# The opening of a two-block network: order of loads, four-quadrant modulation products, other chunk homes

### Which function is being tuned?

```python
def hybrid_layer(x, c, w_ada, b_ada, w_in, b_in, ...):      # first block, S = D = 1024, float32
    mod = (c @ w_ada + b_ada)[:, None, :]                    # 1 x 3072
    shift, scale, gate = jnp.split(mod, 3, axis=-1)
    h = (_layer_norm(x) * (1.0 + scale) + shift).astype(x.dtype)
    p = h @ w_in + b_in
    ...
    filters = implicit_filters(S, filt_w1, ..., filt_freq)
    ...
    res = DEEPNORM_ALPHA * x + (gate * out)
    return _layer_norm(res) * ln_g + ln_b

def implicit_filters(L, w1, b1, w2, b2, w3, b3, w4, freq):
    h = jnp.sin(freq * (_hyena_pos_features(L) @ w1 + b1))   # "network" layers 0, 1, 2
    h = jnp.sin(freq * (h @ w2 + b2))
    h = jnp.sin(freq * (h @ w3 + b3))
    h = h @ w4
    ...
```

### Which lines change?

- The loads of x are issued first on SyncE's queue, and the w_ada chunks wait until half of x has landed. The clearing of `rows` and `wf` moves from GpSimd to VectorE.
- Chunks 0 and 1 of w_ada go to slots 1 and 2, chunks 2 and 3 to slots 3 and 4, so that chunks 4 and 5 (slots 1 and 2) can be loaded after `modulation(0)` and no longer after `modulation(1)`.
- A modulation product is taken in four column quadrants of TensorE, 256 columns each, with c repeated 32 times as the stationary operand (`cond`), rather than in two places of 512 columns with one column of c. One copy takes the result, and 4 instead of 16 small products turn it into columns.
- The gate's bias is added by GpSimd after the product instead of by a product of TensorE, and the gate row is stored in four pieces.
- On VectorE, four statistics run ahead of the first network layer and four behind it; on TensorE and ScalarE networks, columns and roundings stand in another order. The gate product (`modulation(2)`) stands between the halves of `project(0)`. Both weight roundings come before the second half's columns, and ScalarE's decays are put between the roundings of h.

```diff
-    wada = [K.at(place, KT, 512) for place in (SLOT[3], SLOT[4], SLOT[1], SLOT[2], SLOT[1], SLOT[2])]
+    wada = [K.at(place, KT, 512) for place in (SLOT[1], SLOT[2], SLOT[3], SLOT[4], SLOT[1], SLOT[2])]
...
+            load_x(0)
             sp.dma_start(ident, io["ident"]).then_inc(row1_in, 16)
             sp.dma_start(posT[0:66, :], io["posT"]).then_inc(small_in, 16)
+            load_x(1)
             sp.wait_ge(zero_ready, 1)
...
-            for i in range(4):
-                sp.dma_start(xr[i // 2]...).then_inc(x_in[i], 16)
+            load_x(2)
+            load_x(3)
...
+            load_w(0)
+            load_w(1)
             sp.dma_start(delta, bcast_rows(io["deltas"])).then_inc(decay_in, 16)
             sp.dma_start(tcol, io["times"]).then_inc(decay_in, 16)
-            load_w(0)
-            load_w(1)
+            for q in range(4):
+                sp.dma_start(gate_bias[32 * q:32 * q + 32, :], bcast_rows(io["b_ada"][0, ...], 32)).then_inc(bias_in, 16)
...
         def _(pool):
-            nc.gpsimd.memset(rows[:, :, :], 0.0)
-            nc.gpsimd.memset(wf[:, :, :], 0.0).then_inc(zero_ready, 1)
...
+            pool.wait_ge(x_in[1], 16)
             for i in range(4):
                 load_chunk(i)
...
+            pool.wait_ge(mod_done, 1)
+            load_chunk(4)
+            load_chunk(5)
             rest(0)
             rest(1)
-            pool.wait_ge(mod_done, 4)
-            load_chunk(4)
-            load_chunk(5)
+            pool.wait_ge(bias_in, 64)
+            pool.wait_ge(mod_taken, 3)
+            nc.gpsimd.tensor_tensor(gate_row, gate_row, gate_bias, ALU.add).then_inc(gate_sum, 1)
...
             def modulation(pair):
...
-                if pair == 2:
-                    pe.wait_ge(modT_ready, 1)
-                    pe.wait_ge(bias_in, 16)
-                    for e in range(2):
-                        nc.tensor.matmul(PS[64 * e:64 * e + 1, 2 + e, :], one[0:1, 0:1], gate_bias[...], start=True, stop=False)
                 for k in range(KT):
-                    for e, i in enumerate(chunks):
-                        last = nc.tensor.matmul(PS[64 * e:64 * e + 1, 2 + e, :], cols2[:, 39 + k:40 + k], wada[i][:, k, :], ...)
+                    for q in range(4):
+                        last = nc.tensor.matmul(PS[32 * q:32 * q + 32, 2, 0:256], cond[:, k, :], wada[2 * pair + q // 2][:, k, q % 2 * 256:q % 2 * 256 + 256], ...)
...
+            def modulation_columns():
+                pe.wait_ge(mod_taken, 2)
+                for c in range(4):
+                    last = nc.tensor.matmul(PS[:, 3, 4 * c:4 * c + 4], mod[:, c * P:(c + 1) * P], ident[:, 0:P:32], start=True, stop=True)
+                last.then_inc(col_done, 1)
...
-            pe.wait_ge(rows_ready, 1)
             network(0)
-            network(1)
-            modulation(0)
-            x_columns(0, 8)
+            x_columns(0, 3)
             pe.wait_ge(row0_in, 16 * 3)
             nc.tensor.transpose(PS[:, 7, 0:128], rows[:, 0, :], ident).then_inc(rows_tr, 1)
+            network(1)
+            x_columns(3, 8)
+            pe.wait_ge(rows_ready, 1)
+            modulation(0)
+            x_columns(8, 11)
             network(2)
             modulation(1)
-            x_columns(8, 11)
...
-            x_columns(11, 16)
-            project(0)
+            x_columns(11, 13)
+            modulation_columns()
+            x_columns(13, 16)
+            project(0, halves=(0,))
             modulation(2)
+            project(0, halves=(1,))
...
         def _(act):
+            deviations(0)
             network(0)
-            deviations(0)
-            modulation_rows(0)
-            for n in range(4):
-                take_columns(n)
-            network(1)
-            for n in range(4, 8):
+            for n in range(3):
                 take_columns(n)
             round_weights(0)
+            round_weights(1)
+            for n in range(3, 8):
+                take_columns(n)
             deviations(1)
+            modulation_rows(0)
+            network(1)
+            for n in range(8, 11):
+                take_columns(n)
             modulation_rows(1)
-            for n in range(8, 16):
+            for n in range(11, 16):
                 take_columns(n)
             network(2)
-            round_weights(1)
-            round_h(0)
-            round_h(1)
-            decays(0, 0)
-            decays(0, 1)
+            for n in range(8):
+                round_h(n)
+                if n % 2:
+                    decays(0, n // 2)
+            modulation_rows(2)
             take_projection(0)
...
         def _(dve):
-            nc.vector.memset(one, 1.0)
+            nc.vector.memset(rows[:, :, :], 0.0)
+            nc.vector.memset(wf[:, :, :], 0.0).then_inc(zero_ready, 1)
+            for i in range(4):
+                statistics(i)
+            variances(0)
             dve.wait_ge(rows_tr, 1)
...
+            reciprocals(0)
             network(0)
...
+            for i in range(4, NT):
+                statistics(i)
             variances(1)
...
-            reciprocals(1)
-            network(2)
+            network(1, between=1)
...
+            network(2)
-            dve.wait_ge(col_done, 2)
+            dve.wait_ge(col_done, 1)
```

More of the change, by code:

```diff
@@ L246, in front @@
     ident, cols1, cols2, modT, gate = K.at(IDENT, P), K.at(COLS1, N_COLS1), K.at(COLS2, 64), K.at(MODT, 16), K.at(GATE, D)
-    mlpc, hyc, edge, mcol, one = K.at(MLPC, 4), K.at(HYC, 12), K.at(HYC + 12, 12, 2), K.at(MCOL, 1), K.at(ONE, 1)
+    mlpc, hyc, edge, mcol = K.at(MLPC, 4), K.at(HYC, 12), K.at(HYC + 12, 12, 2), K.at(MCOL, 1)
     hT = K.at(HT, KT, S)
-    wada = [K.at(place, KT, 512) for place in (SLOT[3], SLOT[4], SLOT[1], SLOT[2], SLOT[1], SLOT[2])]
+    wada = [K.at(place, KT, 512) for place in (SLOT[1], SLOT[2], SLOT[3], SLOT[4], SLOT[1], SLOT[2])]
     mats = K.at(SLOT[0], 8, 512)
@@ L253, in front @@
     late = K.at(SLOT[5] + 4 * CH, 2, 2, CH)
-    gate_row, gate_bias = K.at(SLOT[5] + 4 * CH, CH), K.at(SLOT[5] + 6 * CH, D)
+    gate_row, gate_bias, cond = K.at(SLOT[5] + 4 * CH, 256), K.at(SLOT[5] + 6 * CH, 256), K.at(SLOT[5] + 6 * CH + 256, KT, 32)
     o = HT_HI
-    mod = K.at(o, D); o += D
+    mod = K.at(o, CH); o += CH
     w4_first, bias_first = K.at(SLOT[5], CH), K.at(SLOT[5] + CH, CH)
@@ L313, in front @@
         var, std, nmr_ready, norm_a = s("var"), s("std"), s("nmr"), s("norm_a")
-        mod_done, mod_taken, col_done, modT_ready, gate_out, hyc_ready = s("mod_done"), s("mod_taken"), s("col"), s("modT"), s("gate_out"), s("hyc")
+        mod_done, mod_taken, col_done, modT_ready, hyc_ready = s("mod_done"), s("mod_taken"), s("col"), s("modT"), s("hyc")
+        gate_sum, gate_out = s("gate_sum"), s("gate_out")
         tr_done, xt_taken, hT_ready, h_hi, h_rest = s("tr"), s("xt"), s("hT"), s("h_hi"), s("h_rest")
@@ L331, in load_matrix, with load_x @@
                 sp.dma_start(mats[:, l, :], io[name][l]).then_inc(mat_in[l], 16)
+            def load_x(i):
+                sp.dma_start(xr[i // 2][:, i % 2 * 2:i % 2 * 2 + 2, :], io["x"][0, 2 * i * P:(2 * i + 2) * P, :].rearrange("(a p) n -> p a n", p=P)).then_inc(x_in[i], 16)
+            load_x(0)
             sp.dma_start(ident, io["ident"]).then_inc(row1_in, 16)
             sp.dma_start(posT[0:66, :], io["posT"]).then_inc(small_in, 16)
+            load_x(1)
             sp.wait_ge(zero_ready, 1)
@@ L340, in _ @@
                     sp.dma_start(wf[HD * d:HD * d + HD, n, HD * d:HD * d + HD], io[name][0]).then_inc(small_in, 16)
-            for i in range(4):
-                sp.dma_start(xr[i // 2][:, i % 2 * 2:i % 2 * 2 + 2, :], io["x"][0, 2 * i * P:(2 * i + 2) * P, :].rearrange("(a p) n -> p a n", p=P)).then_inc(x_in[i], 16)
+            load_x(2)
+            load_x(3)
             sp.dma_start(rows[0:72, 0, :], io["b_in"].rearrange("o (n p) -> (o n) p", p=P)).then_inc(row0_in, 16)
@@ L345, in _ @@
             sp.dma_start(rows[108:120, 0, :], io["conv_b"].rearrange("o (n p) -> (o n) p", p=P)).then_inc(row0_in, 16)
+            load_w(0)
+            load_w(1)
             sp.dma_start(delta, bcast_rows(io["deltas"])).then_inc(decay_in, 16)
             sp.dma_start(tcol, io["times"]).then_inc(decay_in, 16)
-            load_w(0)
-            load_w(1)
+            for q in range(4):
+                sp.dma_start(gate_bias[32 * q:32 * q + 32, :], bcast_rows(io["b_ada"][0, 2 * D + 256 * q:2 * D + 256 * q + 256], 32)).then_inc(bias_in, 16)
             def load_filter(a):
@@ L357, in _ @@
             load_filter(0)
-            sp.wait_ge(fn_sin, 3)
-            sp.dma_start(gate_bias[0:1, :], io["b_ada"][0:1, 2 * D:3 * D]).then_inc(bias_in, 16)
+            sp.wait_ge(fn_arg, 3)
             load_filter(1)
@@ L364, in _ @@
             load_w(2)
-            sp.wait_ge(mod_taken, 6)
-            for e in range(2):
-                sp.dma_start(gate_rows[0:1, e * CH:(e + 1) * CH], gate_row[64 * e:64 * e + 1, :]).then_inc(gate_out, 16)
```

(84 more changed lines are left out.)

### Where does the old version spend its time?

How to read it: one execution, slowest core, us unless ns; L and a number is a source line. 1 busy time by engine, 2 the same in 40 slices (tenths; PEclk the granted TensorE clock), 3 DMA queues, 4 the chain that set the end, 5 groups by cost and what they waited for, 6 DMA issues and landing times. The chain is left out here.

```text
span 2165.1 us, 23548 instructions
## 1 busy us (share of the span) xinstructions
PE 2063.6 (95%) x9579; PEld 1536.3 (71%) x9579; DVE 1069.5 (49%) x1779; ACT 641.8 (30%) x1054; POOL 263.1 (12%) x137
## 2 busy tenths in 40 slices
PE   4798999999999999999999999999999999999997
PEld 1464547688777777777777888677767766789875
DVE  5597979962032332322322322699973335551445
ACT  3623212122223233233333421112224434340332
POOL 1010102112211112111111222000001100040000
PEclk9899999999999999999999999999999999999999
DMA  7312122201311111111111311532021210030100
GB/s 272 131 29 88 36 67 89 91 24 47 114 30 41 30 49 30 40 40 40 32 38 30 108 53 34 185 99 76 25 33 49 63 68 10 11 124 32 58 40 39
DMA packets 128083, 135.26 MB, mean 62 GB/s; under 512 B 14667, under 2 KB 107282, under 8 KB 126937
## 3 DMA queue, kind: packets, MB, share of 16 engines
q1 hardware_dynamic: 122683, 111.58, 16.3%
q0 software_dynamic: 5152, 22.15, 2.7%
q10 hardware_dynamic: 142, 0.03, 0.0%
HBM read 116.77 MB, written 15.80 MB: 61 GB/s over the span
## 5 line engine op out<-in xcount | busy, mean ns | idle before, releaser
L175 PE MATMUL banks<-h_hi,fr_w_rest 128*128 128x512 f32 x1152 | 467.1, 405 | 15.1 <-DVE h_rest L949 8.6
L176 PE MATMUL banks<-h_rest,fr_w_hi 128*128 128x512 f32 x1152 | 452.1, 392 | 0.0
L177 PE MATMUL banks<-h_hi,fr_w_hi 128*128 128x512 f32 x1152 | 451.9, 392 | 0.0
L175 PEld LDWEIGHTS banks<-h_hi,fr_w_rest 128*128 128x128 f32 x1152 | 217.8, 189 | 87.2 <-issue 38.6
L177 PEld LDWEIGHTS banks<-h_hi,fr_w_hi 128*128 128x128 f32 x1152 | 217.7, 189 | 47.7
L176 PEld LDWEIGHTS banks<-h_rest,fr_w_hi 128*128 128x128 f32 x1152 | 218.1, 189 | 42.9 <-issue 1.2
L1544 DVE COPY arena<-banks 128x768 f32<-128x768 f32 (+1 forms) x64 | 52.8, 825 | 371.9 <-PE banks L1305 371.9
L1225 POOL TENSOR_TENSOR fr_w_rest<-arena,fr_w_hi 128x1024 fp32r<-128x1024 f32 x45 | 107.6, 2391 | 529.5 <-ACT fr_w_hi L1388 529.5
L1411 ACT ACTIVATE arena<-banks,arena 128x512 f32<-128x512 f32 x92 | 63.2, 687 | 261.9 <-PE banks L177 261.9
L802 DVE SCALAR_TENSOR_TENSOR arena<-arena 128x1024 f32<-128x1024 f32 (+4 forms) x120 | 131.4, 1095 | 4.1
L413 POOL TENSOR_TENSOR fr_w_rest<-arena,fr_w_hi 128x1024 fp32r<-128x1024 f32 x27 | 69.8, 2584 | 476.5 <-ACT fr_w_hi L670 476.5
(11 more groups left out here) (363 smaller groups left out, 3436.5 us busy)
## 6 DMA issues: line engine op xcount, KB each, us to landing
arena<-in_w_in SPq DMA_DIRECT2D x80, 512.0 KB, 3.8
arena<-in_w_ada POOLq DMA_DIRECT2D x6, 2048.0 KB, 19.6
arena<-in_w_out SPq DMA_DIRECT2D x10, 512.0 KB, 7.7
arena<-in_x SPq DMA_DIRECT2D x4, 1024.0 KB, 19.6
arena<-in_fwd SPq DMA_DIRECT2D x16, 256.0 KB, 3.0
filter_spectra<-arena POOLq DMA_DIRECT2D x2, 2048.0 KB, 7.9
arena<-in_inv SPq DMA_DIRECT2D x16, 256.0 KB, 2.6
arena<-filter_spectra SPq DMA_DIRECT2D x2, 2048.0 KB, 8.3
```

The costliest lines, as they stand in the source:

```text
L175: nc.tensor.matmul(out, ll, rh, start=start, stop=False)
L176: nc.tensor.matmul(out, lh, rl, start=False, stop=False)
L177: return nc.tensor.matmul(out, lh, rh, start=False, stop=stop)
```

### What were the times without the change?

| what | value |
|---|---|
| median of three runs | 2166.55 us (2163.29 to 2166.77) |
| profiled execution, own time | 2166.91 us |
| profiled execution, span | 2165.1 us |
| granted TensorE clock, mean | 0.988 |
| TensorE busy | 2063.6 us (95%) |
| VectorE busy | 1069.5 us (49%) |
| ScalarE busy | 641.8 us (30%) |
| GpSimd busy | 263.1 us (12%) |

### What was expected?

It took the late first product, then VectorE, later TensorE, as the limits. 17 us from the earlier first product and 8 from the gate product, taken as 24, gave 2166.5 - 24 = 2142.5; predicted 2143 us, range 2136 to 2155.

### What happened to the run time?

The edit hardly moved the run time (-0.25%).

The changed kernel takes 2161.96 us (median of nine runs, 2159.11 to 2163.27), the kernel before 2166.55 us beside it: a ratio of 0.9975 with a 95% interval of 0.9965 to 0.9986. It is faster, by 4.6 us, where 24 were forecast. The profiled execution took 2159.11 us, the lowest of the nine, with a span of 2157.3 us at a granted clock of 0.986; the other runs had 0.984 to 0.986.

The account below looks back on a forecast made before the run.

Parts of the forecast that it names:

- x first, so the statistics begin near 5 us: Kernel's opening: with x issued first, VectorE's statistics start from about 5 us, where x had landed at 18.41.
- The third reduction ends near 51 instead of 60, and the first product starts at 57, for 17 us gained: Opening: VectorE's third sine reduction ends near 51 us, TensorE's first large product starts at about 57 instead of 73.93.
- The gate product falls from 13 us to some 4.5, for 8 us gained: TensorE before the second projection tile: chunks loaded earlier and 32 products of half the columns, four at a time.
- Four quadrants work side by side: Modulation products on TensorE: four products run at a time instead of two, so the gate's 32 take some 4.5 us.
- The rival: Quadrants run one after another, adding 6 us to each of three products; with late chunks 2173 us; chance of slower 0.03.
- The rival's price of 0.43 us for a pair: Modulation products on TensorE: the time per pair seen before the change, used for 32 products run one after another.
- The shift lasts to the end: After the filter rows start: VectorE and later TensorE run unchanged work, so the 24 us shift should survive to the end.
- VectorE sets the pace up to 300 us: From the filter rows on: VectorE is the limit, 97.01 of 100 us busy at 200 to 300, later TensorE.

### Why was the prediction wrong?

**The outcome and its main cause.** The change made the kernel 4.6 us faster (2166.55 to 2161.96 us), not 24. The first large product starts at 75.97 us instead of 73.93, because two roundings of w_in were placed early in ScalarE's program, where they waited 6.17 and 8.94 us for tiles that landed only at about 32 and 42 us, and held up column copies, transposes and the second square root behind them. With these two roundings put back alone, the kernel took 2146.88 us and the first product started at 62.17. With the roundings left and the tiles loaded before the second half of x it took 2148.2 us. So about 14 to 15 us of expected gain were lost at this one place.

**x first, so the statistics begin near 5 us.** Right: 5.76 us against 18.41.

**The third reduction ends near 51 instead of 60, and the first product starts at 57, for 17 us gained.** This step failed. The third reduction ended at 71.8 and nothing was gained; 2.0 us were lost. The sum had followed VectorE's chain of statistics and reductions and took ScalarE as ready at each hand-over. It named the one rounding that leaves the end of ScalarE's program and not the place it goes to. These are ScalarE's rows in the profile of before, then that of GpSimd, then how long the two w_in tiles took from issue to landing, with their issues at 15.8 and 18.4 us:

```profile
42.45 2.05 ACT L652 COPY arena<-banks 128x512 f32<-128x512 f32 x4
...
48.68 1.08 ACT L670 CAST fr_w_hi<-arena 128x1024 fp32r<-128x1024 f32 x1
...
69.25 1.03 ACT L670 CAST fr_w_hi<-arena 128x1024 fp32r<-128x1024 f32 x1
...
70.36 2.35 POOL L413 TENSOR_TENSOR fr_w_rest<-arena,fr_w_hi 128x1024 fp32r<-128x1024 f32 x1 [18.18 <-ACT fr_w_hi L670]
```

```profile
L328 SPq DMA_DIRECT2D arena<-in_w_in x2: 2572/9627/16682, 15.8 to 18.4; - x2
DMA to landing us min/median/max: 25.9/26.3/26.8
```

The roundings at 48.68 and 69.25 us waited for nothing, so no row showed a wait. But the tiles had landed only at about 42 and 45 us (issue and time to landing added up), so a rounding placed behind column copies that now start at 24.8 us had to wait. In the changed kernel the tiles are issued at 8.7 and 9.1 us and land at about 32 and 42: earlier by some 10 and 3 us, where the copies moved up by 17.7. The DMA engines move as much between 20 and 40 us in both kernels (383 and 373 GB/s). With the roundings put back, the third reduction ended at 56.2 and the first product came at 62.17: even then 5 us later than forecast. By its timeline two VectorE steps beside GpSimd's remainders account for 4.8 of them: 3.34 us instead of 0.16 ahead of the second reduction, and 2.84 instead of 1.21 for the first remainder of h.

**What else the opening lost.** GpSimd's two remainders fell on a reduction step of VectorE with two inputs from SBUF, which took 6.11 us instead of 1.23. Held back until the reduction was over, with nothing else changed, they gave 4.7 us (2157.26 us). The Trainium skill, in "SBUF — State Buffer" under "Who interferes with whom", says that a VectorE instruction with two SBUF inputs contends with a GpSimd instruction that reads SBUF, and that the port pair which they share is an exclusive lock. The trace agrees: the step is longer by 4.88 us, the two remainders take 4.65, and the step ends 1.1 us after the second of them. The profile of before already had such a row: the first remainder of h took 2.53 us, and the next ones 1.21, while GpSimd formed a remainder of w_in from 70.36 to 72.71.

**The gate product falls from 13 us to some 4.5, for 8 us gained.** Right in mechanism, a little small: 3.66 us without any wait, where the product with its bias and waits took 13.1 in these rows of before, from the last product ahead of it to the first behind it:

```profile
89.24 0.39 PE L177 MATMUL banks<-h_hi,fr_w_hi 128*128 128x512 f32 x1
...
92.59 8.73 PE L486 MATMUL banks<-arena 128*1 128x512 f32 x32
102.72 0.47 PE L175 MATMUL banks<-h_hi,fr_w_rest 128*128 128x512 f32 x1 [1.39 <-ACT arena L641]
...
104.27 1.13 PE L466 MATMUL banks<-arena 64*128 64x512 f32 x4
```

That is 9.5 us. (The forecast took its 17 and 8 us together as 24.) Another 2.0 come from the place between the halves of the first projection tile: the tile's own 48 products took 15.7 us before, with short waits for VectorE, and take 13.7 with the gate product in their midst. From the first large product to the first filter product it is thus 18.73 us instead of 30.34. This is what the measured gain consists of: 11.6 us saved behind the first product, less 2.0 us lost ahead of it, makes 9.6, of which 7.8 reach the end of the profiled run. Making the gate product alone 7.84 us longer cost 7.8 us of time, which shows that it lies on the chain.

**Four quadrants work side by side.** Right. The rival, that they run one after another, was not what happened: 64 instructions took 3.66 us in alternating quadrants and 11.50 us when neighbours shared one. The rival's price of 0.43 us for a pair in the kernel before was low for the gate product, whose 16 pairs took 8.73 us, 0.55 each; for the 32 products one after another it gave 13.8 us, where 11.50 were measured. In the Trainium skill, "TensorEngine Tiling (Array Packing)" says under "Key Properties" that different tiles can load weights and multiply in parallel; these two numbers agree with it.

**The shift lasts to the end.** Right: first products at 75.97, 72.15, 64.51 and 62.17 us went with times of 2161.96, 2157.26, 2148.2 and 2146.88 us (the change as it is; the remainders held back; the tiles loaded earlier; the roundings put back). Between the first and the last that is 13.8 us of start for 15.1 us of time. With the roundings put back, the profiled span was 22.4 us below that of the kernel before, near the 24 forecast. That VectorE sets the pace up to 300 us, as the forecast had it, is less sure: with the roundings put back TensorE was busy 96.5 us of the 100 between 200 and 300, and VectorE 85.7.

**What stays open.** The medians of before and after differ by 4.6 us and the two profiled runs by 7.8 us; the profiled one of after is the fastest of nine. Its time went with the granted clock: 2159.11 to 2160.58 us in the three runs at 0.986, 2161.96 to 2163.27 in the five at 0.984. Why most runs had the lower clock is not known. Of the 9.6 us, 8.8 are left at 320 us and 7.5 at 380, as SyncE's rows show, first of before, then of after:

```profile
323.95 0.43 SPq L380 DMA_DIRECT2D arena<-filter_spectra  x1
...
385.43 11.25 SPq L328 DMA_DIRECT2D arena<-in_w_in  x2
```

```profile
315.11 0.43 SPq L387 DMA_DIRECT2D arena<-filter_spectra  x1
...
377.92 11.25 SPq L329 DMA_DIRECT2D arena<-in_w_in  x2
```

Between 340 and 380 us the granted clock was 0.91 after and 0.96 before, which goes with the 1.3 us lost there; no run tested it.

### What carries over to other kernels?

When an engine's work is moved earlier in an in-order program, list what each moved instruction waits for and when that lands; a load that caused no wait in the old profile may only have been early enough for the old place. Here the old profile had the landings, at about 42 and 45 us, for work that was moved to 26. Everything behind it on that engine waits along, and the bill is shown at other engines under other names (here as VectorE waiting for a square root). A product split over quadrants paid here only with neighbouring instructions in different quadrants (3.66 us); in the other order it took 11.50 us, more than the 8.73 of the product that it replaced. So the quadrant belongs in the innermost loop.

### What did the runs show of the hardware?

- Products of 128x32 by 128x256 (two instructions each) took 0.057 us per instruction in alternating quadrants and 0.18 us one quadrant at a time (3.66 and 11.50 us for 64, at a granted clock of 1.00 both times): a factor of 3.1. The serial figure was estimated at 0.11.
- A VectorE step with two SBUF inputs beside a GpSimd remainder of 128x1024 (2.35 us) did not end before it, whichever had started first by the profile (spans on GpSimd are rough). Steps of 128x1024 ended 1.1 us after GpSimd's last remainder: 58.77 against 57.68 in the changed kernel, 46.05 against 44.96 with the tiles loaded earlier, 73.79 against 72.71 in the kernel before. The fold of 2.71 us does the same (103.60 against 102.52).
- A small step was held as well: one of 128x4 took 3.34 us where it takes 0.16, with the roundings put back, and ended with GpSimd (39.26 against 39.24). How small the step is did not protect it.
